# Spread of the chosen weights as two one-pass products, with one group of tokens between the halves of a step's scores

## The diff under test

`first` is split into a high half (ScalarE, rounded to the one-pass type F32R) and a low half (VectorE, a subtraction), and `spread` makes two one-pass products per token that add up in PSUM, in place of one product of F32 tiles. VectorE makes the low half of group g-1 behind the one-hot tiles of group g. `spread(g)` waits for the low half. In layer 0 one of a step's two groups moves between the halves of the step's scores; in layer 1 the single group moves there. The low half lies in the memory of `first`.

```diff
+        with nc.sbuf_tensor(f"pr_hot1{l}", [P, 2, G, P], F32) as first:
+            pass
+        first_lo = sb("hot1_lo", [P, 2, G, P], F32R, scope=middle)
+        first_hi = sb("hot1_hi", [P, G, P], F32R, scope=middle)[:, :, :], K.junk_r[:, :].rearrange("p (g c) -> p g c", g=G)
+        second = sb("hot2", [P, 2, G, P], F32R, scope=middle)
...
                 def spread(g):
-                    pe.wait_ge(hots_made, g + 1)
+                    pe.wait_ge(hots_lo, g + 1)
                     for b in range(2):
...
                         for i in range(4):
-                            last = pe.matmul(K.ps[6 + b][:, i * P:(i + 1) * P], second[:, g % 2, 4 * b + i, :], first[:, g % 2, 4 * b + i, :],
-                                             start=True, stop=True)
+                            q0 = 4 * b + i
+                            pe.matmul(K.ps[6 + b][:, i * P:(i + 1) * P], second[:, g % 2, q0, :], first_hi[g % 2][:, q0, :], start=True, stop=False)
+                            last = pe.matmul(K.ps[6 + b][:, i * P:(i + 1) * P], second[:, g % 2, q0, :], first_lo[:, g % 2, q0, :], start=False, stop=True)
                         last.then_inc(paired, 1)
...
                 for n in range(first_v):
-                    score(n)
+                    m = n - PH
+                    for j in range(2):
+                        score(n, j)
+                        for g in groups_after(m)[j:j + 1]:
+                            spread(g)
...
+                def hots_high(g):
+                    act.wait_ge(hots_made, g + 1)
+                    act.activation(first_hi[g % 2], first[:, g % 2, :, :], ACT.Copy).then_inc(hots_hi, 1)
...
+                    for j in range(2 if m >= 0 else 0):
+                        take_scores(m, j)
+                        for g in groups_after(m)[j:j + 1]:
+                            take_spread(g)
+                            if g + per_step < n_groups:
+                                hots_high(g + per_step)
...
-                    for g in groups_after(m):
-                        take_spread(g)
+                    if m + 1 == spread_from:
+                        for g in range(per_step):
+                            hots_high(g)
...
+                def hots_low(g):
+                    dve.wait_ge(hots_hi, g + 1)
+                    dve.tensor_tensor(first_lo[:, g % 2, :, :], first[:, g % 2, :, :], first_hi[g % 2].bitcast(F32), ALU.subtract).then_inc(hots_lo, 1)
+
                 for g in range(n_groups):
                     if g >= 2:
                         dve.wait_ge(paired, 2 * g - 2)
...
                     last.then_inc(hots_made, 1)
+                    if g:
+                        hots_low(g - 1)
+                hots_low(n_groups - 1)
```

More of the change, by code:

```diff
@@ L1286, in peer @@
         choice = sb("choice", [P, 3, tw], scope=middle)
-        first = sb("hot1", [P, 2, G, P], scope=middle)
-        second = sb("hot2", [P, 2, G, P], scope=middle)
+        with nc.sbuf_tensor(f"pr_hot1{l}", [P, 2, G, P], F32) as first:
[3 more added lines that the diff above has]
+        second = sb("hot2", [P, 2, G, P], F32R, scope=middle)
         buf = sb("buf", [P, 2, P, 64], scope=middle)
@@ L1306, in peer @@
         names = ["w_in0", "w_in1", "w_in2", "w_in3", "keys_in", "hi_ready", "lo_ready", "scored", "freed", "key_scored", "sc_copied", "topped",
-                 "step", "shifted", "exped", "picked", "turned", "chosen", "hots_made", "paired", "copied",
+                 "step", "shifted", "exped", "picked", "turned", "chosen", "hots_made", "hots_hi", "hots_lo", "paired", "copied",
                  "g_stored0", "g_stored1", "s_stored0", "s_stored1", "s_stored2", "ada_in0", "ada_in1", "row_ready", "row_copied",
@@ L1311, in peer @@
                 (block, w_in0, w_in1, w_in2, w_in3, keys_in, hi_ready, lo_ready, scored, freed, key_scored, sc_copied, topped,
-                 step, shifted, exped, picked, turned, chosen, hots_made, paired, copied,
+                 step, shifted, exped, picked, turned, chosen, hots_made, hots_hi, hots_lo, paired, copied,
                  g_stored0, g_stored1, s_stored0, s_stored1, s_stored2, ada_in0, ada_in1, row_ready, row_copied,
@@ L1409, in _, with score @@
             def _(pe):
-                def score(n):
-                    if n:
+                def score(n, j):
+                    if n and not j:
                         pe.wait_ge(lo_ready, n)
[L1413 to L1420, removed]
+                    i = 2 * n + j
+                    if i >= 4:
+                        pe.wait_ge(freed, i - 3)
+                    for k in range(KD):
+                        last = products_of(pe, K.ps[i % 4][:, 0:tw], weights(n, k, slice(j * P, (j + 1) * P)),
+                                           both(hT, rows, k, slice(t0, TALL)), k == 0, k == KD - 1)
+                    last.then_inc(scored, 1)
                 def match_keys(m):
@@ L1468, in _ @@
                         match_keys(n - 1)
-                    m = n - PH
                     if m in turn_at:
                         turn(turn_at.index(m))
-                    for g in groups_after(m):
-                        spread(g)
                     if ada_after(m) is not None:
@@ L1521, in take_query, with take_scores @@
                         act.activation(q[:, m % 2, j, :], K.ps[(2 * m + j) % 4][:, 0:tw], ACT.Copy).then_inc(freed, 1)
[L1523 to L1529, removed]
+                def take_scores(m, j):
+                    i = 2 * (PH + m) + j
+                    act.wait_ge(scored, i + 1)
+                    if m >= 3:
+                        act.wait_ge(s_stored[m % 3], 16 * (m // 3))
+                    act.activation(act_s[:, m % 3, j, :], K.ps[i % 4][:, 0:tw], ACT.Gelu_apprx_tanh).then_inc(freed, 1)
+                def hots_high(g):
+                    act.wait_ge(hots_made, g + 1)
+                    act.activation(first_hi[g % 2], first[:, g % 2, :, :], ACT.Copy).then_inc(hots_hi, 1)
                 def copy_scores(m):
@@ L1579, in _ @@
                         take_query(n)
-                    else:
-                        take_scores(m)
+                    for j in range(2 if m >= 0 else 0):
[4 more added lines that the diff above has]
+                                hots_high(g + per_step)
                     if 1 <= n <= PH:
@@ L2664, in build @@
         K.ident, K.ones, K.tri, K.iota = sb("ident", [P, P]), sb("ones", [P, P]), sb("tri", [P, P]), sb("iota", [P, P])
+        with nc.sbuf_tensor("junk_r", [P, D], F32R) as junk_r:
+            K.junk_r = junk_r
         K.junk, K.small = sb("junk", [P, D]), sb("small", [P, 256])
```

## The computation

```python
s = jnp.einsum('nhpk,pek->nhpe', q, keys)
v_top, i_top = lax.top_k(s, PEER_TOPK)
...
e = i1 * N_KEYS + i2
g = jax.nn.softmax(sc.astype(jnp.float32), axis=-1).astype(hb.dtype)
a = jax.nn.gelu(jnp.einsum('nhkd,nd->nhk', u_tab[e], hb)) * g
return jnp.einsum('nhk,nhkd->nd', a, v_tab[e])
```

## Baseline

| what | value |
|---|---|
| time, median of 3 runs | 4991.02 us (4985.24 to 4991.22) |
| the profiled execution: its time / its span | 4996.75 us / 4995.0 us |
| TensorE matmul busy | 4427.7 us (89%) |
| VectorE / ScalarE / GpSimd busy | 52% / 33% / 19% |
| mean granted TensorE clock, share of full speed | 0.931 |
| building of the one-hot tiles, layer 0 / layer 1 | from about 967 us / up to 3195 us |

### Its profile

One profiled execution on the slowest core, in us unless ns is written; L12 is line 12 of the kernel. 1 busy time (PEld: TensorE's weight loads), 2 busy tenths in 40 slices (PEclk: granted clock), 3 DMA queues, 4 the chain that ended last, 5 costly groups with the idle time before them and its releaser, 6 DMA issues. The chain is left out here.

```text
span 4995.0 us, 60626 instructions
## 1 busy us (share of the span) xinstructions
PE 4427.7 (89%) x24318; PEld 3695.3 (74%) x24318; DVE 2616.1 (52%) x5014; ACT 1666.8 (33%) x2046; POOL 924.7 (19%) x222
## 2 busy tenths in 40 slices
PE   7889989999999999999779889899978758966688
PEld 1766568888875688888667789888867758865587
DVE  0644458787830244444564699526664445522465
ACT  0333123333331222222343444444443124431343
POOL 0322024332332100000242565530000200000000
PEclk9899999999999999999889999999988879976799
DMA  7232213455465565555343456678852025440254
GB/s 251 77 106 72 76 69 123 131 177 177 174 237 193 173 207 189 198 190 196 96 133 129 153 169 228 243 234 283 282 197 80 5 78 157 145 139 22 89 157 139
DMA packets 453172, 770.71 MB, mean 154 GB/s; under 512 B 19982, under 2 KB 324142, under 8 KB 432634
## 3 DMA queue, kind: packets, MB, share of 16 engines
q1 hardware_dynamic: 452268, 764.68, 46.3%
q10 hardware_dynamic: 624, 2.15, 0.2%
HBM read 663.37 MB, written 103.38 MB: 154 GB/s over the span
## 5 line engine op out<-in xcount | busy, mean ns | idle before, releaser
L1401 POOL TENSOR_TENSOR pr_wlo<-pr_w,pr_whi 128x2048 fp32r<-128x2048 f32 x142 | 668.3, 4707 | 1077.6 <-ACT pr_whi L1514 1077.6
L113 PE MATMUL bank<-hThi_l,pr_whi 128*128 128x512 f32 (+1 forms) x2304 | 791.3, 343 | 45.3 <-POOL pr_wlo L1401 35.3
L113 PE MATMUL bank<-hTlo_l,pr_whi 128*128 128x512 f32 (+1 forms) x2304 | 779.3, 338 | 0.0
L113 PE MATMUL bank<-hThi_l,pr_wlo 128*128 128x512 f32 (+1 forms) x2304 | 779.1, 338 | 0.0
L113 PE MATMUL bank<-pr_whi,pr_ahi 128*128 128x512 f32 x1536 | 598.9, 390 | 7.3 <-DVE pr_alo L1675 7.1
L1514 ACT ACTIVATE pr_whi<-pr_w 128x2048 fp32r<-128x2048 f32 x270 | 515.3, 1908 | 252.1 <-DMA pr_w<-peer_v_in 236.5
L113 PE MATMUL bank<-pr_whi,pr_alo 128*128 128x512 f32 x1536 | 597.7, 389 | 0.0
L113 PE MATMUL bank<-pr_wlo,pr_ahi 128*128 128x512 f32 x1536 | 597.6, 389 | 0.0
L1652 DVE TENSOR_SCALAR pr_hot<-iota,pr_choice 128x128 f32<-128x128 f32 x768 | 465.1, 606 | 107.6 <-PE bank L1449 93.9
L113 PEld LDWEIGHTS bank<-hThi_l,pr_whi 128*128 128x128 f32 x2304 | 442.0, 192 | 103.8 <-POOL pr_wlo L1401 39.6
L113 PEld LDWEIGHTS bank<-hThi_l,pr_wlo 128*128 128x128 f32 x2304 | 441.7, 192 | 45.7
(11 more groups left out here) (482 smaller groups left out, 8376.9 us busy)
## 6 DMA issues: line engine op xcount, KB each, us to landing
pr_w<-peer_u_in SPq DMA_DIRECT2D x128, 1024.0 KB, 5.8
pr_w<-peer_v_in SPq DMA_DIRECT2D x128, 1024.0 KB, 5.0
dense_weights<-pr_buf SPq DMA_DIRECT2D x12, 4096.0 KB, 17.3
gu_w<-ffn_w_up_in SPq DMA_DIRECT2D x88, 512.0 KB, 5.3
mx_w<-w_in_in SPq DMA_DIRECT2D x32, 1024.0 KB, 5.0
expert_scores<-pr_s SPq DMA_DIRECT2D x64, 512.0 KB, 6.9
pr_gs<-expert_scores SPq DMA_DIRECT2D x64, 512.0 KB, 5.8
pr_g<-dense_weights SPq DMA_DIRECT2D x64, 512.0 KB, 7.1
```

The source lines that it names most:

```text
L113: ins = pe.matmul(psum, a, b, start=first and i == 0, stop=last and i == len(terms) - 1)
L1401: pool.tensor_tensor(w_lo[:, n % ring, :, :], wt[:, n % ring, :, :], w_hi[:, s, :, :].bitcast(F32), ALU.subtract).then_inc(lo_ready, 1)
```

## Measured

New time over old: 1.0523, so slower.

The change made the kernel slower: 5251.62 us (median of 4 runs, 5248.29 to 5255.62) against 4991.12 us (now also of 4 runs), a ratio of 1.0523 (95% interval 1.0505 to 1.0541). That is 260 us more; about 95 us were forecast.

The account below looks back on a forecast made before the run. Before, TensorE bounds layer 0 and VectorE has no idle time in layer 1; afterwards VectorE's chain loses at most 51 and 80 us, less GpSimd time coming back, about 95 us in all: 5085 us, range 5015 to 5135.

Parts of the forecast that it names:

- the chain: Spread: tiles of g+1 wait for products of g-1, low half of g follows, then its products; 6.0 us per group.
- what TensorE gains: Spread: cheaper records save about 0.8 us of TensorE a group, 51 us over 64 groups, where TensorE bounds.
- 3.7 us for a group's one-hot tiles: VectorE in the spread: a pair of one-hot tiles issues every 0.46 us, so a group costs 3.7 us.
- 1.14 us for the subtraction: VectorE in the spread: subtracting 1024 columns per group takes half of 2.285 us, some 1.14 us.
- about 1.2 us for spread and signals: Spread, per group: the part of the 6.0 us beside 3.7 us of tiles and 1.1 us of subtraction.
- 4.2 us once a step: VectorE in both layers: one operation is held 4.6 us during GpSimd's subtraction, some 4.2 us lost.
- 16.2 us a step in layer 0: Layer 0 with the change: 2 x 6.0 + 4.2 = 16.2 us a step against 14.6.
- 10.2 us in layer 1: Layer 1 step with the change: 6.0 + 4.2 = 10.2 us against 7.7.
- the most that could be lost: Upper limits of the loss: 32 x 1.6 = 51 us in layer 0, 32 x 2.5 = 80 us in layer 1.
- 0.07 us for a one-pass product of 128 columns: TensorE in the spread: estimated time of one pass, against 0.12 us for a record before.
- GpSimd's time coming back in VectorE's new idle time: Both layers: where GpSimd's time falls into VectorE's new idle time, up to about 1 us a step returns.
- layer 1's step before as 7.7 us: Layer 1 before the change: 50 us hold 104 VectorE operations, 6.5 groups, or 7.7 us a step.

## Afterwards

### Why the prediction was right in sign and wrong in size

**Main cause.** The spread hands groups of one-hot tiles from VectorE to TensorE through two buffers. In the changed kernel the low half of group g is made after the one-hot tiles of group g+1, and these wait for the products of g-1. With two buffers VectorE can no longer work ahead: it stands while TensorE finishes a group, and TensorE then stands while VectorE builds the next. Added alone to the kernel before (F32 products, no halves, the group moved between the halves of the scores, and one more wait of VectorE for the products of the group before), this wait made 5199.53 us out of 4998.24: 201 us, against the 260 us of the whole change. The move alone took 5001.9 us, so it costs nothing that shows. With the wait taken out of the changed kernel by a third buffer, and all the added work kept, 5060.47 us were left.

**Right: the chain, and that it outweighs what TensorE gains.** Named in the prediction, and shown by both of these runs. Right too: 3.7 us for a group's one-hot tiles (3.6 measured) and 1.14 us for the subtraction (1.21 measured).

**Wrong: the time that VectorE stands per group, the term that was mis-sized.** The prediction added up VectorE's chain: 3.7 us of tiles, 1.1 us of subtraction and "about 1.2 us for spread and signals" for each group, and 4.2 us once a step in which a GpSimd operation holds VectorE up. It got 16.2 us a step in layer 0 and 10.2 us in layer 1, and took even that as the most that could be lost. About 18.4 and 12.0 us were measured. VectorE's rows between 1202.41 and 1239.95 us (two steps of layer 0) give 19.4 us of work, 5.9 us held by GpSimd and 12.3 us of standing (2.10, 4.04, 2.66 and 3.46 us): 3.1 us a group, not 1.2. Two steps of layer 1, from 3254.64 to 3278.56 us, hold 9.7 us of work, 6.3 us held and 7.9 us of standing (4.17 and 3.77 us): 4.0 us a group. Over the whole stretches it is the same (who waited for whom in layer 0, then layer 1; us in total, times, longest):

```profile
DVE pr_hot L1669 <- PE bank L1453: 181.0, 62, 4.2
```

```profile
DVE pr_hot L1669 <- PE bank L1453: 120.5, 30, 4.9
```

VectorE's timeline of the changed kernel in layer 1:

```profile
3254.64 0.35 DVE L1669 TENSOR_SCALAR pr_hot<-iota,pr_choice 128x128 f32<-128x128 f32 x1 [3.77 <-PE bank L1453]
...
3258.26 1.22 DVE L1662 TENSOR_TENSOR pr_hot_lo<-pr_hot,junk_r 128x1024 fp32r<-128x1024 f32 x1
3263.66 2.33 DVE L1669 TENSOR_SCALAR pr_hot<-iota,pr_choice 128x128 f32<-128x128 f32 x1 [4.17 <-PE bank L1453]
...
3268.82 4.64 DVE L1669 TENSOR_SCALAR pr_hot<-iota,pr_choice 128x128 f32<-128x128 f32 x1
...
3273.58 1.21 DVE L1662 TENSOR_TENSOR pr_hot_lo<-pr_hot,pr_hot_hi 128x1024 fp32r<-128x1024 f32 x1
3278.56 0.35 DVE L1669 TENSOR_SCALAR pr_hot<-iota,pr_choice 128x128 f32<-128x128 f32 x1 [3.77 <-PE bank L1453]
```

Three things made the step longer than the sum.

- *The products did not become cheaper.* The prediction set 0.07 us for a one-pass product of 128 columns, an estimate with no row behind it (a straight line through 0.23 us at 512 columns and 0.12 us at 256 would give it). They issue every 0.11 us, as the records of the F32 products did, and there are as many: 16 a group, 1.8 us. Nothing was gained on TensorE: with the third buffer, where it is full in layer 0, that stretch took 461.2 us against 456.1 before. The wait behind the products is 1.8 us, not 1.1.
- *A step is not one chain, it is two halves, and in each the later engine counts.* In layer 0 a half with no GpSimd operation in it is bound by TensorE: 24 score products at 0.23 us and 1.8 us for the group are 7.3 us at full clock, not the 6.0 us of VectorE's chain, and 8.9 us were measured (1213.13 to 1222.02) since part of the scores ran at half clock. The other half took 10.7 us by VectorE (1202.41 to 1213.13). The prediction added two chains of 6.0 us and one hold by GpSimd, and left out that TensorE is the later one in one of the halves.
- *TensorE's clock falls where it stands, and the prediction had no term for that.* From 3274.84 us, after 5.43 us of standing, the 16 products of a group took 3.4 us in place of 1.8, and the score products behind them issued every 0.21 us in place of 0.12, for 15 of them. TensorE's whole stretches, layer 0 and layer 1, first before and then with the change (window, length, busy us and records of TensorE's products, its weight loads, VectorE, ScalarE and GpSimd, granted clock, DMA share, GB/s):

```profile
981.70:1438.40 456.70, 456.70 (x2508) 395.68 (x2508) 360.49 (x992) 169.61 (x222) 145.15 (x31) 1.00 0.51 174
2952.00:3201.00 249.00, 238.88 (x2000) 237.66 (x2000) 242.51 (x487) 118.00 (x158) 144.12 (x31) 0.99 0.62 212
```

```profile
976.20:1561.60 585.40, 508.41 (x2524) 430.14 (x2524) 397.50 (x1055) 226.97 (x286) 146.94 (x32) 0.92 0.39 135
3084.00:3455.40 371.40, 289.98 (x1999) 286.94 (x1999) 240.84 (x511) 147.28 (x188) 140.03 (x31) 0.78 0.42 144
```

For nearly the same records TensorE was busy 51.7 us longer in layer 0 and 51.1 us longer in layer 1. Its idle time grew by 77.0 us (from none) and by 71.3 us (from 10.1). So of the 251 us some 148 are TensorE standing and some 103 are the same products at a lower clock. This is an account of TensorE's time and not an experiment: no run held the clock, and how much the change would cost at full clock stays open.

**Right, but outweighed: GpSimd's time coming back in VectorE's new idle time.** Up to about 1 us a step was forecast. In the two pairs of steps above VectorE was held 5.9 and 6.3 us, about 3.0 us a step and not 4.2, so this much did come back; the standing grew by more.

**The rest.** The prediction took layer 1's step before as 7.7 us from one window of 50 us; over the whole stretch it is 8.0. Layer 1 keeps 46 us of its loss with the third buffer, and these are not simply its 32 subtractions: VectorE then stands 45.8 us for ScalarE's high halves, in a kernel that also has one buffer of weights fewer. What the added work costs by itself in layer 1 was not separated.

### What to carry to other kernels

Before a stage is added to a double-buffered hand-over, write down for one buffer who waits for whom from fill to release: a stage that lags by one group takes the second buffer, and two engines that overlapped then take turns; a third buffer gave 191 us back here, and the stage right behind its own group 129 us. Then take each half of a step by itself with the engine that ends last in it, since slack in one half does not pay for the other. And where TensorE is made to stand, put products at half rate into the sum: here its busy time grew by 103 us for the same products.

### What the runs showed of the hardware

**A one-pass product of 128 columns is bound by something other than its columns.** At full clock products of 256 columns issue every 0.12 us and products of 128 columns every 0.11 us; at a granted clock of 0.50 both issue every 0.21 us. TensorE's timeline of the changed kernel, at the passage from 512-column scores to the group's products, and then its weight loads there:

```profile
1200.47 0.22 PE L1452 MATMUL bank<-pr_hot_hi,pr_hot 128*128 128x128 f32 x1
1200.53 0.28 PE L1453 MATMUL bank<-pr_hot_lo,pr_hot 128*128 128x128 f32 x1
1200.64 0.27 PE L1452 MATMUL bank<-pr_hot_hi,pr_hot 128*128 128x128 f32 x1
1200.76 0.27 PE L1453 MATMUL bank<-pr_hot_lo,pr_hot 128*128 128x128 f32 x1
```

```profile
1200.25 0.19 PEld L1452 LDWEIGHTS bank<-pr_hot_hi,pr_hot 128*128 128x128 f32 x1
1200.48 0.19 PEld L1453 LDWEIGHTS bank<-pr_hot_lo,pr_hot 128*128 128x128 f32 x1
1200.59 0.19 PEld L1452 LDWEIGHTS bank<-pr_hot_hi,pr_hot 128*128 128x128 f32 x1
1200.70 0.19 PEld L1453 LDWEIGHTS bank<-pr_hot_lo,pr_hot 128*128 128x128 f32 x1
```

The first product, whose weights were loaded beneath a long score product, is followed 0.06 us later; from then on products and weight loads both go every 0.11 us. This fits weight loads of 128 columns as the limit; no run changed the loads alone, so it is argued and not shown. The Trainium skill (TensorE: Matmul & The Clock Gate, section "LDWEIGHTS (loading the stationary operand)") puts the nanoseconds of a load at its columns divided by 1.2, which for 128 gives an estimate of 107 ns. The 0.11 us at full clock agree with it; at half clock the loads go every 0.21 us, and there the measurement decides. The Trainium skill (TensorE: Matmul & The Clock Gate, section "Back-to-back issue gap") has about 81 ns for streams of 128-column products; with these F32R tiles the trace has 0.11 us, and the measurement decides.

**TensorE that has stood runs at half clock, not always at once.** Two windows of the changed kernel, columns as above:

```profile
1213.21:1216.60 3.39, 3.39 (x10) 2.65 (x9) 3.39 (x16) 0.51 (x1) 0.00 (x0) 0.50 1.05 440
...
3274.84:3278.30 3.46, 3.46 (x16) 3.46 (x17) 0.00 (x0) 0.60 (x1) 0.00 (x0) 0.50 0.02 5
```

A clock of 0.50 is 1.2 GHz of 2.4. In layer 1, after 5.43 us of standing, the products issued every 0.21 us from the first one on, against 0.11 us at a clock of 1.00. In layer 0, after 3.16 us of standing, the 16 products still issued every 0.11 us (granted clock 1.00 from 1211.08 to 1212.92), and the clock was 0.50 only behind them, where the 512-column score products issued every 0.43 us in place of 0.23.

**VectorE is held until GpSimd's operation ends.** An operation of 0.34 us took 4.12 us (at 1202.41) and 4.64 us (at 3268.82) while a GpSimd subtraction of 4.61 and 4.53 us ran (from 1201.84 and from 3268.84). The Trainium skill (SBUF — State Buffer, section "SBUF: two separate sides") describes the port pair that both engines share as an exclusive lock for the whole instruction; the trace agrees, as both were held to within 0.1 us of GpSimd's end. It does not show that the earlier starter wins: at 3268.82 the record of the held operation starts 0.02 us before GpSimd's.
